# Two-layer streaming encoder: the second layer (mLSTM) with DMA transposes, norm scales in the weights, queries by chunk, and another order

## The chip, the cores and the metric

The kernel runs on the eight cores of one Trainium2 chip. Each core takes one of the eight prompt streams (4096 frames) and one of the eight sample streams (32 frames), with all the weights. The cores exchange nothing. The metric is the device time in microseconds (us) of the slowest core.

## What is computed

Each layer is `x + rmsnorm(mixer(rmsnorm(x)))` on rows of 1024 values. Layer 0 is a pooling mixer beside a banded attention; the change doesn't touch it. Layer 1 is an mLSTM with four heads of 256 values, in chunks:

```python
proj = h @ w_in                       # q, k, v, o, z of 1024 columns each, and 8 gates
m_t = max(inter, max(dmat)); a = exp(inter - m_t)
s   = (q k^T) * exp(dmat - m_t)
num = a * (C q) + s v                 # the read-out of the state C, and the chunk's own part
den = a * (n q) + sum(s)
h   = num / max(|den|, exp(-m_t))
C_new = decay * C + (v * wgt)^T k     # the update, one matrix of 256x256 for each head
out = layernorm(h) * gain * sigmoid(o) * silu(z)
y   = out @ w_out
```

`w_in` has 1024 x 5128 values, `w_out` 1024 x 1024. The input norm has a scale for each of the 1024 columns (`norm_pre`), and the head norm too (`gain`). Matrix products run on bf16 operands and add in fp32.

## The kernel before

The program is written by hand, engine by engine. `l0_order` and `l1_order` write one list of steps for each layer, and each engine's function (`pe1` for TensorE, `act1` for ScalarE, `dve1` for VectorE, `pool1` for GpSimd, `sp1` for SyncE, which issues the DMAs) walks through that list and does its part of each step. So the list sets the order on all five engines, and each of them works strictly in that order. Semaphores, counted by `Sig`, join them; `Banks` keeps the book of the PSUM banks and says what has to be emptied before a bank is filled again. Layer 1 starts when layer 0 has ended on all engines.

Layer 1 works on chunks of 128 frames: first the sample chunk `"s"` (32 rows), then chunks 0 to 31 of the prompt. Four chunks make a tile. Its work for one chunk is:

- `ld`, `sq`, `h`: rows of x are loaded (`xr`), ScalarE sums the squares, GpSimd takes the root, ScalarE writes the scaled rows `h` in bf16.
- `hT`: TensorE transposes `h` (8 blocks of 128x128, L1379), and VectorE copies them from PSUM to `hT` times the norm scale (`scaled_T`, L1626).
- `k`, `v`, `o`, `z`: two products of 128x512 each, with 8 matmuls (L1405); a step `lead` issues the first four matmuls of one, and the step of its own name the last four, so that short steps fall into its middle. `q` is made once for a tile, in the transposed form and 8 steps, with all 512 frames of the tile moving. `gate` too is made for a tile.
- `g1` to `g4`: the chain of the gates for a tile, over ScalarE, VectorE and TensorE (`gT`, L1432, in the bank `pS`), 1 to 4 products after `gate`. Its result `gsb` scales `v`, `Cb` and `Cf`.
- `kT`: TensorE transposes `ktok`, ScalarE copies (L1546).
- `S`: q times k in the bank `pS`; VectorE masks it into `St` (L1734).
- `ro`: two halves (two heads each) in the two banks `pR`: four matmuls with the state `Cb` and two with `St` and `wv`. `ln` (VectorE, from L1746 to L1762), a power on GpSimd (L1844) and `ln2` (L1768) make the numbers of the head norm, `hc` (ScalarE, L1596) applies them and empties `pR`.
- `upd`: 8 matmuls (L1470), each into the one bank `pU`, and each added to the state `Cf` by VectorE (L1792) before the next may write. `cb` makes the bf16 copy `Cb` of a head for the next chunk.
- `outm` (VectorE, L1777), `outT` (TensorE L1379, VectorE L1626 with the gain), `out`: two products. `y` (VectorE, L1802) and `rms` (GpSimd: a scaling L1860 and the sum with x, L1864) finish the rows, SyncE stores them.

Chunk c's loop also holds the read-out, update and norm of the chunk before (`p`) and the output of the one before that (`pp`). The projections, `hT`, `kT`, `outT` and the state's way in and out share four banks `pD` in rotation.

All the weights of layer 1 (`W1`, `Wg`) are loaded by GpSimd's queue at the start of the layer, from fp32 to bf16: gates, k, o, z, v, q, out. `fence` at the end of a layer waits for all semaphores.

## Time and profile before

| | us |
|---|---|
| median of three runs | 2324.82 |
| lowest and highest of the three | 2320.38 and 2325.71 |
| the profiled execution | 2321.06 |
| its span, first to last instruction, slowest core (7) | 2319.5 |
| the spans of the eight cores | 2292.1 to 2319.5 |
| busy on core 7: TensorE | 1699.6 (73% of the span) |
| VectorE | 1095.0 (47%) |
| ScalarE | 869.3 (37%) |
| GpSimd | 500.5 (22%) |

The mean granted TensorE clock of the span is 0.870 of full speed on core 7 (0.868 to 0.876 on the eight). The busy time of an engine is the time in which an instruction of it is under way; neighbouring matmuls overlap, so that the duration of one says more than its share. Layer 0 takes the first 1046 us, then the weights of layer 1 arrive, and from about 1150 us on the profile repeats with each tile of four chunks, until the last chunk's steps at 2266 us. All the rows are of core 7.

### The profile page before, as it was taken

To read this page: it belongs to the slowest core of one execution; us is meant where nothing else is said; L and a number is where in the kernel's file an instruction comes from. 1 tells how busy PE (TensorE), PEld (TensorE's weight loads), DVE (VectorE), ACT (ScalarE), POOL (GpSimd) and SP (SyncE) were. 2 spreads that over 40 slices of the span, in tenths; PEclk is the share of its full clock that TensorE was granted. 3 is DMA by queue.
4 is the path that set the end of the run, shared out by engine and by line. 5 is a ranking of instruction groups with operands and counts; after the bars stand their busy time and mean duration, and the time that the engine had idled before them with its cause. 6 is when DMAs were issued, how large, how long until landed. Compare 5 with 4: busy or idle time off the path is not lost.

```text
span 2319.5 us, 30137 instructions; the slowest of 8 cores (2292.1 to 2319.5 us)
## 1 busy us (share of the span) xinstructions
PE 1699.6 (73%) x9201; PEld 777.4 (34%) x9201; DVE 1095.0 (47%) x2105; ACT 869.3 (37%) x1451; POOL 500.5 (22%) x595
## 2 busy tenths in 40 slices
PE   0487787877878787540588788888878888788884
PEld 0232232323323232230234343444444444344431
DVE  0155444544455545410236555464655646556463
ACT  0343343443434333320344443444444444443331
POOL 1021222221212212111002212221212212212222
PEclk9998888988988898765789898898989998899996
DMA  9311203121211111129801111111111101111011
GB/s 156 92 31 28 91 19 91 35 75 46 64 64 55 60 60 46 55 63 158 148 30 49 55 37 46 37 55 46 55 37 46 55 28 55 46 37 37 19 42 59
DMA packets 53485, 134.04 MB, mean 58 GB/s; under 512 B 7853, under 2 KB 19909, under 8 KB 53330
## 3 DMA queue, kind: packets, MB, share of 16 engines
q1 hardware_dynamic: 36530, 109.96, 14.7%
q0 software_dynamic: 16800, 22.17, 6.5%
q8 instruction: 79, 1.29, 0.2%
q14 instruction: 76, 0.62, 0.1%
HBM read 116.06 MB, written 38.21 MB: 67 GB/s over the span
## 4 chain that ended last, share of the span: by engine, by line
PE 34%; DVE 12%; issue 4%; DMA 1%; ACT 1%; another core or an unknown queue 1%; POOL 1%; DVEq 0%; SPq 0%; ACTq 0%; POOLq 0%
PE pD L1405 26%; DVE ln L1758 2%; DVE outm L1777 2%; PE pD L1379 2%; PE pU L1470 2%; DVE hT L1626 1%; PE pR L1457 1%; DMA ysb<-sn 1%; PE pS L1432 1%; DVE Cf L1792 1%; PE pR L1462 1%; DVE wv L1713 1%; DVE tz L1722 1%; DVE bs L1748 1%
## 5 line engine op out<-in xcount | busy, mean ns | idle before, releaser
L1405 PE MATMUL pD<-W,hT 128*128 128x512 bf16 (+1 forms) x2112 | 573.1, 417 | 4.7 <-ACT ktok L1508 2.6
L654 PE MATMUL pD<-hT,W 128*128 128x512 bf16 x1280 | 310.9, 397 | 2.6 <-ACT tA L805 1.5
L1405 PEld LDWEIGHTS pD<-W,hT 128*128 128x128 bf16 (+1 forms) x2112 | 216.5, 105 | 248.6 <-issue 78.2
L876 ACT ACTIVATE ex<-pS 128x1024 bf16<-128x1024 f32 (+3 forms) x156 | 154.4, 990 | 197.6 <-PE pS L709 197.0
L669 PE MATMUL pD<-W,mixedT 128*128 128x512 bf16 (+1 forms) x528 | 148.3, 435 | 80.7 <-DVE ysb L996 39.5
L1078 DVE TENSOR_TENSOR ex<-ex,E 128x512 bf16<-128x512 bf16 (+2 forms) x156 | 82.7, 533 | 258.4 <-ACT ex L876 257.7
L1792 DVE SCALAR_TENSOR_TENSOR Cf<-Cf,gsb,pU 128x257 f32<-128x257 f32 x264 | 126.8, 480 | 142.7 <-PE pU L1470 141.2
L654 PEld LDWEIGHTS pD<-hT,W 128*128 128x128 bf16 x1280 | 122.3, 101 | 166.5 <-issue 45.2
L1470 PE MATMUL pU<-wv,ktok 128*128 128x257 bf16 (+1 forms) x264 | 80.2, 304 | 114.7 <-DVE Cf L1792 114.7
L1405 PE MATMUL pD<-hT,W 128*128 128x512 bf16 (+1 forms) x576 | 118.8, 359 | 18.9 <-DMA W<-w1in 18.9
L1596 ACT ACTIVATE hc<-pR,ln 128x256 f32<-128x256 f32 (+1 forms) x132 | 66.8, 557 | 174.7 <-DVE ln L1768 174.7
L1405 PE MATMUL pD<-W,outT 128*128 128x512 bf16 (+1 forms) x528 | 129.9, 387 | 1.5 <-DVE outT L1626 1.5
L977 DVE RECIPROCAL rr<-pDn 128x512 f32<-128x512 f32 x32 | 107.4, 3357 | 35.6 <-PE pDn L728 35.4
L723 PE MATMUL pN<-ex,Vr 128*64 128x512 bf16 (+1 forms) x480 | 67.2, 335 | 70.6 <-DVE mixedT L985 45.9
L1508 ACT ACTIVATE ktok<-pD 128x512 bf16<-128x512 f32 (+1 forms) x66 | 39.2, 595 | 207.2 <-PE pD L1405 207.2
L1584 ACT ACTIVATE Cb<-Cf,gsb 128x514 bf16<-128x514 f32 x132 | 93.9, 716 | 43.9 <-DVE gsb L1703 43.9
L1836 POOL TENSOR_SCALAR ms<-ms 128x1 f32<-128x1 f32 (+1 forms) x33 | 7.4, 225 | 462.5 <-ACT junk L1519 462.4
L1713 DVE TENSOR_TENSOR wv<-pD,gsb 128x512 bf16<-128x512 f32 (+1 forms) x66 | 45.6, 691 | 127.6 <-PE pD L1405 127.6
L669 PEld LDWEIGHTS pD<-W,mixedT 128*128 128x128 bf16 (+1 forms) x528 | 53.1, 108 | 157.2 <-issue 120.8
L1860 POOL TENSOR_SCALAR ysb<-ysb,prs 128x1024 f32<-128x1024 f32 (+1 forms) x33 | 94.5, 2863 | 49.2 <-DVE ysb L1802 44.1
L648 PE MATMUL pD<-identb,h 128*128 128x128 bf16 (+1 forms) x264 | 21.5, 229 | 113.4 <-ACT h L832 92.7
L812 ACT ACTIVATE junk<-pD 128x512 bf16<-128x512 f32 (+1 forms) x66 | 39.4, 597 | 173.2 <-PE pD L669 173.2
(205 smaller groups left out, 2588.8 us busy)
## 6 DMA issues: line engine op xcount, KB each, us to landing
xr<-xp SPq DMA_DIRECT2D x32, 512.0 KB, 3.9
xq<-xp SPq DMA_DIRECT2D x32, 512.0 KB, 4.5
x1d<-xq SPq DMA_DIRECT2D x32, 512.0 KB, 2.9
xr<-x1d SPq DMA_DIRECT2D x32, 512.0 KB, 3.3
xq<-x1d SPq DMA_DIRECT2D x32, 512.0 KB, 4.0
yp<-xq SPq DMA_DIRECT2D x32, 512.0 KB, 2.9
W<-w1in POOLq DMA_DIRECT2D x5, 2048.0 KB, 58.8
W<-w0in POOLq DMA_DIRECT2D x6, 1024.0 KB, 35.3
```

The source lines that it names most:

```text
L654: i = e.matmul(out=out, lhsT=W0[:, kc, co:co + 128], rhs=rhs[:, kc, :], start=kc == 0, stop=kc == 7)
L669: i = e.matmul(out=bank(key)[0:nt, :], lhsT=chunk(kc), rhs=W0[:, kc, 3072 + hf * 512:3584 + hf * 512], start=kc == 0, stop=kc == 7)
L723: e.matmul(out=pN[r0:r0 + 64, i0 * 128:i1 * 128], lhsT=Vr[:, blk, hp * 128 + r0:hp * 128 + r0 + 64], rhs=ex[:, b, hh, i0 * 128:i1 * 128], ...
L876: e.activation(out=ex[:, b, :, c0:512], in_=pS[:, :, c0:512], func=AF.Exp, scale=0.125).then_inc(*S["a_exp"].tick(s[1:]))
L977: e.reciprocal(out=r, in_=pDn[:, 0:n]).then_inc(*S["v_nrm"].tick("rc", m, hp))
L1078: e.tensor_tensor(out=x, in0=x, in1=t, op=ALU.mult).then_inc(*S["v_PT"].tick(s[1:]))
L1405: i = e.matmul(out=out, lhsT=lhs, rhs=rhs, start=kc == 0, stop=kc == 7)
L1470: e.matmul(out=pU[:, 0:257], lhsT=ktok[0:nt, sl3(c), n * 128:(n + 1) * 128], rhs=wv[0:nt, sl3(c), n // 2, :], start=True, stop=True).then_ ...
L1584: e.activation(out=Cb[:, hh, :, :], in_=Cf[:, hh, :, :], func=AF.Copy, scale=gsb[:, par(tile_of(c)), k:k + 1]).then_inc(*S["a_C"].tick("cb ...
L1713: e.tensor_tensor(out=wv[0:nt, sl3(c), 2 * hf:2 * hf + 2, 0:256], in0=ring(s)[0:nt, :].rearrange("p (h k) -> p h k", h=2), in1=G[:, 2 * hf ...
L1792: e.scalar_tensor_tensor(out=Cf[:, hh, cc, :], in0=Cf[:, hh, cc, :], scalar=gsb[:, par(tile_of(c)), k:k + 1], in1=pU[:, 0:257], op0=ALU.mu ...
L1860: e.tensor_scalar(out=y, in0=y, scalar1=b, scalar2=None, op0=ALU.mult).then_inc(*S["g_res"].tick("scale1", c))
```

## The change

Layer 1 gets another list of steps and other buffers; layer 0 is the same.

- `hT`, `kT` and `outT` are no longer made by TensorE. SyncE issues three DMA transposes for each chunk, from SBUF to SBUF (128x1024 bf16, 256 KB). 24 matmuls and three copies from PSUM for each chunk go away.
- The norm scales `norm_pre` and `gain` are multiplied into the weights by VectorE, once (step `ws`: 8 instructions for each of k, q, v, o, z, out and the gates). The loads come in the order k, q, v, o, z, out.
- `q` is made for one chunk: two steps of 32 matmuls with 128 frames moving, in place of eight steps of 8 with 512 for each tile. `hT` keeps six chunks.
- `upd` has two banks (`pU`, by the parity of the step), and comes in pairs between whole products. `lead` is gone. `pS` is gone: `S` and `gT` use the four banks in rotation. `Cb` is double.
- `gate` of a tile is made in the last chunk before it; `gT` comes 8 products after it rather than 3.
- The second half of `ro` comes after q, v and the first output product, rather than after z, out, out and o. Rows are loaded and normed five chunks ahead, rather than four.
- At the end the state's transposes (`ctr`) come ahead of the last two products.

```diff
-            for n, name in ((1, "g1"), (2, "g2"), (3, "gT"), (4, "g4")):
-                after(n, (name, s[1]))
+            if s[1] == "s":
+                for name in ("g1", "g2", "gT", "g4"):
+                    put((name, "s"))
+            else:
+                for n, name in ((1, "g1"), (2, "g2"), (8, "gT"), (9, "g4")):
+                    after(n, (name, s[1]))
...
+    def chunk(n):
+        c = CHUNKS[n]
+        gate = [("gate", tile_of(CHUNKS[n + 1]))] if n + 1 < len(CHUNKS) and n % 4 == 0 else []
+        out = [("xq", CHUNKS[n - 2]), ("out", CHUNKS[n - 2], 0), ("out", CHUNKS[n - 2], 1)] if n >= 2 else []
+        nxt = n + 1 < len(CHUNKS)
+        seq = [("k", c, 0)]
+        if n == 0:
+            seq = [("ws", "k")] + seq
+        seq += have(n - 1, ("S",))
+        seq += have(n + 5, ("sq",))
+        seq += [("k", c, 1)]
+        seq += have(n - 1, ("ro", 0), ("ln", 0))
+        seq += have(n + 5, ("h",)) + have(n + 7, ("ld",))
+        seq += [("q", c, 0)]
+        seq += gate
+        seq += have(n - 1, ("ln2", 0), ("hc", 0))
+        seq += have(n - 1, ("upd", 0), ("upd", 1))
+        seq += [("q", c, 1)]
+        seq += have(n - 1, ("upd", 2), ("upd", 3))
+        seq += [("v", c, 0)]
+        seq += (have(n, ("cb", 0)) + have(n, ("cb", 1))) if n >= 2 else []
+        seq += [("v", c, 1)]
+        seq += out[:2]
+        seq += have(n - 1, ("ro", 1), ("ln", 1))
+        seq += out[2:]
+        seq += have(n - 1, ("ln2", 1))
+        seq += [("o", c, 0)]
+        seq += have(n - 1, ("hc", 1))
+        seq += have(n - 1, ("upd", 4), ("upd", 5))
+        seq += [("z", c, 0)]
+        seq += have(n - 1, ("upd", 6), ("upd", 7))
+        seq += [("o", c, 1)]
+        seq += (have(n, ("cb", 2)) + have(n, ("cb", 3))) if n >= 2 else []
+        seq += have(n - 1, ("outm",)) + have(n - 1, ("outT",))
+        seq += [("z", c, 1)]
+        return seq
...
-            hT = sb1("hT1", [128, 8, 512], BF16)
-            qT = sb1("qT1", [128, 8, 512], BF16)
+            hT = sb1("hT1", [128, 6, 8, 128], BF16)
+            qT = sb1("qT1", [128, 2, 8, 128], BF16)
...
-            Cb = sb1("Cb", [128, 4, 2, 257], BF16)
+            Cb = sb1("Cb", [128, 2, 4, 2, 257], BF16)
...
-            pS = ps1("pS1", [128, 512])
             pR = ps1("pR1", [128, 2, 512])
-            pU = ps1("pU1", [128, 512])
+            pU = ps1("pU1", [128, 2, 512])
...
+                    if kind == "q":
+                        c, hf = s[1:]
+                        nt = rows_of(c)
+                        need_free(s)
+                        has_hT(c)
+                        weights(kind)
+                        for f4 in range(4):
+                            fc = 4 * hf + f4
+                            for kc in range(8):
+                                i = e.matmul(out=ring(s)[:, f4 * 128:f4 * 128 + nt], lhsT=W1[:, kc, fc * 128:(fc + 1) * 128], rhs=hT[:, sl6(c), kc, 0:nt],
+                                             start=kc == 0, stop=kc == 7)
+                        i.then_inc(*S["pe_bank"].tick(s))
+                    elif kind == "gate":
+                        r = s[1]
+                        nt = rows_of(tile_chunks(r)[0])
+                        need_free(s)
+                        weights(kind)
+                        for j, c in enumerate(tile_chunks(r)):
+                            has_hT(c)
+                            for kc in range(8):
+                                i = e.matmul(out=ring(s)[0:36, j * 128:j * 128 + nt], lhsT=Wg[:, kc, :], rhs=hT[:, sl6(c), kc, 0:nt], start=kc == 0, stop=kc == 7)
+                        i.then_inc(*S["pe_bank"].tick(s))
...
-                        e.matmul(out=pU[:, 0:257], lhsT=ktok[0:nt, sl3(c), n * 128:(n + 1) * 128], rhs=wv[0:nt, sl3(c), n // 2, :], start=True,
+                        e.matmul(out=pU[:, n % 2, 0:257], lhsT=ktok[0:nt, sl3(c), n * 128:(n + 1) * 128], rhs=wv[0:nt, sl3(c), n // 2, :], start=True,
                                  stop=True).then_inc(*S["pe_upd"].tick(c, n))
...
-                        if back(c, 1) is not None:
-                            q.wait_ge(*S["pe_ro"].at(back(c, 1), hh // 2))
+                        if back(c, 2) is not None:
+                            q.wait_ge(*S["pe_ro"].at(back(c, 2), hh // 2))
                         k = 32 + 4 * in_tile(c) + hh
-                        e.activation(out=Cb[:, hh, :, :], in_=Cf[:, hh, :, :], func=AF.Copy, scale=gsb[:, par(tile_of(c)), k:k + 1]).then_inc(*S["a_C"].tick("cb", c, hh))
+                        e.activation(out=Cb[:, sl2(c), hh, :, :], in_=Cf[:, hh, :, :], func=AF.Copy, scale=gsb[:, par(tile_of(c)), k:k + 1]).then_inc(*S["a_C"].tick("cb", c, hh))
...
+                    if kind == "ws":
+                        what = s[1]
+                        if what == "gate":
+                            q.wait_ge(*S["d_w1g"].at(1))
+                        else:
+                            q.wait_ge(*S["d_w1" + what].at(0))
+                        for kc in range(8):
+                            w = Wg[:, kc, :] if what == "gate" else W1[:, kc, COL[what]:COL[what] + 1024]
+                            gain = gml_t[:, kc:kc + 1] if what == "out" else gpre_t[:, 1, kc:kc + 1]
+                            i = e.tensor_scalar(out=w, in0=w, scalar1=gain, scalar2=None, op0=ALU.mult)
+                        i.then_inc(*S["v_w"].tick(what))
                     elif kind == "g1":
...
+                    elif kind == "h":
+                        c = s[1]
+                        nt = rows_of(c)
+                        q.wait_ge(*S["a_h"].at("l1", c))
+                        if back(c, 6) is not None:
+                            q.wait_ge(*S["pe_bank"].at("z", back(c, 6), 1))
+                        if back(c, 2) is not None:
+                            q.wait_ge(*S["d_hT%d" % sl2(c)].at("l1", back(c, 2)))
+                        e.dma_start_transpose(out=hT[:, sl6(c), :, 0:nt], in_=h[0:nt, sl2(c), :]).then_inc(*S["d_hT%d" % sl2(c)].tick("l1", c))
+                    elif kind == "kT":
+                        c = s[1]
+                        nt = rows_of(c)
+                        q.wait_ge(*S["a_bank"].at("k", c, 1))
+                        if back(c, 2) is not None:
+                            q.wait_ge(*S["pe_S"].at("S", back(c, 2)))
+                            q.wait_ge(*S["d_kT%d" % sl2(c)].at(back(c, 2)))
+                        e.dma_start_transpose(out=kT[:, sl2(c), :, 0:nt], in_=ktok[0:nt, sl3(c), :]).then_inc(*S["d_kT%d" % sl2(c)].tick(c))
+                    elif kind == "outT":
+                        c = s[1]
+                        nt = rows_of(c)
+                        q.wait_ge(*S["v_out"].at(c))
+                        if back(c, 1) is not None:
+                            q.wait_ge(*S["pe_bank"].at("out", back(c, 1), 1))
+                        if back(c, 2) is not None:
+                            q.wait_ge(*S["d_oT%d" % sl2(c)].at(back(c, 2)))
+                        e.dma_start_transpose(out=outT[:, :, 0:nt], in_=outm[0:nt, :]).then_inc(*S["d_oT%d" % sl2(c)].tick(c))
```

**TensorE, one chunk in the middle of a tile, from `S` to the read-out.** Before:

```order
L1446 MATMUL pS<-qT,kT 128x128 x8
L1379 MATMUL pD<-identb,h 128x128 x8
L1405 MATMUL pD<-W,hT 128x512 x8
L1379 MATMUL pD<-identb,outm 128x128 x8
L1405 MATMUL pD<-W,hT 128x512 x8
L1379 MATMUL pD<-identb,ktok 128x128 x8
L1457 MATMUL pR<-Cb,qT 128x257 x4
L1462 MATMUL pR<-wv,St 128x257 x2
L1405 MATMUL pD<-W,hT 128x512 x8
L1405 MATMUL pD<-W,outT 128x512 x4
L1470 MATMUL pU<-wv,ktok 128x257
```

The same place in the changed kernel, up to the second half of the read-out:

```order
L1401 MATMUL pD<-qT,kT 128x128 x8
L1369 MATMUL pD<-W,hT 128x512 x8
L1411 MATMUL pR<-Cb,qT 128x257 x4
L1416 MATMUL pR<-wv,St 128x257 x2
L1348 MATMUL pD<-hT,W 128x128 x32
L1424 MATMUL pU<-wv,ktok 128x257 x2
L1348 MATMUL pD<-hT,W 128x128 x32
L1424 MATMUL pU<-wv,ktok 128x257 x2
L1369 MATMUL pD<-W,hT 128x512 x16
L1379 MATMUL pD<-W,outT 128x512 x8
L1411 MATMUL pR<-Cb,qT 128x257 x4
L1416 MATMUL pR<-wv,St 128x257 x2
```

The three groups of 8 transposes (`identb`) are gone, the queries (`pD<-hT,W`, 32 matmuls of 128 columns) stand in each chunk, the updates `pU` come in pairs, and between `S` and the first `pR` one product is left.

**SyncE's queue, one chunk.** Before:

```order
L1907 DMA yp<-xq 128x1024 [waits s_g_res]
L1901 DMA xq<-x1d 128x1024 [waits s_d_y0]
L1880 DMA xr<-x1d 128x1024 [waits s_a_h]
```

After:

```order
L1831 DMA_TRANSPOSE hT<-h 128x8x128 [waits s_a_h,s_pe_bank,s_d_hT1]
L1815 DMA xr<-x1d 128x1024
L1839 DMA_TRANSPOSE kT<-ktok 128x8x128 [waits s_a_bank,s_pe_S,s_d_kT0]
L1862 DMA xq<-x1d 128x1024 [waits s_d_y0]
L1868 DMA yp<-xq 128x1024 [waits s_g_res]
L1848 DMA_TRANSPOSE outT<-outm 128x8x128 [waits s_v_out,s_pe_bank,s_d_oT1]
```

The queue was three plain transfers long; now each transpose stands between two others and waits for its source in that order.

**SyncE's queue at the start of the layer, from the constants (`bgc`) to the sample's state (`sC`, `sn`).** Before:

```order
L1887 DMA bgc<-bgate 4x1 x2
L1880 DMA xr<-x1d 128x1024 [waits s_a_h]
L1890 DMA xq<-sC 128x2x256 x4
L1891 DMA ysb<-sn 8x128
L1892 DMA mall<-sm 4x1
```

After:

```order
L1822 DMA bgc<-bgate 4x1 x2
L1831 DMA_TRANSPOSE hT<-h 128x8x32 [waits s_a_h]
L1815 DMA xr<-x1d 128x1024
L1831 DMA_TRANSPOSE hT<-h 128x8x128 [waits s_a_h]
L1815 DMA xr<-x1d 128x1024
L1831 DMA_TRANSPOSE hT<-h 128x8x128 [waits s_a_h,s_d_hT0]
L1815 DMA xr<-x1d 128x1024
L1831 DMA_TRANSPOSE hT<-h 128x8x128 [waits s_a_h,s_d_hT1]
L1815 DMA xr<-x1d 128x1024
L1831 DMA_TRANSPOSE hT<-h 128x8x128 [waits s_a_h,s_d_hT0]
L1815 DMA xr<-x1d 128x1024
L1851 DMA xq<-sC 128x2x256 x4
L1852 DMA ysb<-sn 8x128
```

The loads of the state, for which the layer's first matmuls on TensorE with `identf` wait, now stand behind the rows and transposes of five chunks.

## Rows read from the trace of the kernel before

**Rows 1.** Busy by stage: length, busy us (instructions) of PE, PEld, DVE, ACT, POOL, clock, DMA.
```profile
1270.00:1400.00 130.00, 108.22 (x574) 54.38 (x571) 73.35 (x176) 54.40 (x96) 33.65 (x36) 0.90 0.14 48
```

**Rows 2.** Timeline, TensorE: chunk 0 begins, and the first step after the last chunk.
```profile
1150.43 1.89 PE L1405 MATMUL pD<-W,hT 128*128 128x512 bf16 x8
...
2265.76 1.06 PE L1446 MATMUL pS<-qT,kT 128*128 128x128 bf16 x8
```

**Rows 3.** Waits of TensorE, 1250 to 2250 us: us in total, times, longest.
```profile
PE pU L1470 <- DVE Cf L1792: 93.2, 51, 2.9
...
PE pS L1432 <- DVE ddg L1688: 46.8, 7, 6.7
...
PE pD L1379 <- DVE outm L1777: 31.2, 29, 1.3
```

**Rows 4.** Timeline, TensorE, steady part: start, us, engine, line, tiles, count.
```profile
1333.18 1.89 PE L1405 MATMUL pD<-hT,W 128*128 128x512 bf16 x8
1334.90 0.27 PE L1470 MATMUL pU<-wv,ktok 128*128 128x257 bf16 x1
...
1354.06 0.61 PE L1379 MATMUL pD<-identb,ktok 128*128 128x128 bf16 x8
1354.50 0.61 PE L1457 MATMUL pR<-Cb,qT 128*128 128x257 bf16 x4
1354.95 0.39 PE L1462 MATMUL pR<-wv,St 128*128 128x257 bf16 x2
```

**Rows 5.** TensorE in stretches of 4 us: length, busy (instructions), granted clock, DMA.
```profile
1446.00:1450.00 4.00, 3.50 (x18) 1.00 0.00 0
1450.00:1454.00 4.00, 0.00 (x0) 0.74 0.43 131
...
1458.00:1462.00 4.00, 4.00 (x16) 0.50 0.00 0
```

**Rows 6.** Timeline: the first instruction on TensorE after that stop.
```profile
1456.18 3.54 PE L1432 MATMUL pS<-identf,AC 4*128 4x4 f32 x16 [6.69 <-DVE ddg L1688]
```

**Rows 7.** Timeline, GpSimd, VectorE and TensorE around 1425 us.
```profile
1423.17 2.34 POOL L1864 TENSOR_TENSOR xq<-ysb,xq 128x1024 f32<-128x1024 f32 x1
...
1423.37 2.15 DVE L1758 TENSOR_TENSOR ln<-ln,gsb 128x2 f32<-128x2 f32 x1
...
1426.72 0.27 PE L1470 MATMUL pU<-wv,ktok 128*128 128x257 bf16 x1 [2.86 <-DVE Cf L1792]
```

**Rows 8.** Groups of instructions by shape, VectorE, 1250 to 2250 us.
```profile
L1626 DVE TENSOR_TENSOR outT<-pD,gml_t 128x1024 bf16<-128x1024 bf16 x29 | 35.5, 1225 | 28.0 <-PE pD L1379 28.0
```

**Rows 9.** Timeline, VectorE: first and last step of a read-out half (ln, ln2).
```profile
1442.34 0.16 DVE L1746 COPY ln<-pR 128x2 f32<-128x2 f32 x1 [1.69 <-PE pR L1462]
...
1445.10 0.16 DVE L1768 SCALAR_TENSOR_TENSOR ln<-mv,ln 128x2 f32<-128x2 f32 x1 [0.17 <-POOL ln L1844]
```

**Rows 10.** DMA issues: KB each, median us from issue to landing.
```profile
xr<-x1d SPq DMA_DIRECT2D x32, 512.0 KB, 3.3
...
C_p<-hc SPq DMA_DIRECT2D x4, 256.0 KB, 2.8
...
Vr<-cv POOLq DMA_DIRECT2D x1, 512.0 KB, 11.7
```

**Rows 11.** Timeline, SyncE and TensorE, start of the second layer.
```profile
1060.71 8.25 SPq L1890 DMA_DIRECT2D xq<-sC  x4
...
1098.54 3.65 PE L1483 MATMUL pD<-identf,xq 128*128 128x128 f32 x16 [58.32 <-DMA ysb<-sn]
...
1141.88 1.87 PE L1405 MATMUL pD<-hT,W 128*128 128x32 bf16 x64 [18.93 <-DMA W<-w1in]
```

**Rows 12.** Line L1880, the loads of rows, 1040 to 1300 us.
```profile
DMA to landing us min/median/max: 3.2/3.9/26.9
```

**Rows 13.** Groups of instructions by shape, VectorE, before 1100 us.
```profile
L1008 DVE CAST E<-ysb 128x1024 bf16<-128x1024 f32 x2 | 1.3, 690 | 3.2 <-DMA ysb<-mask 3.2
L1037 DVE TENSOR_TENSOR E<-E,ysb 128x1024 bf16<-128x1024 bf16 x1 | 1.2, 1218 | 0.0
```

286 lines of the change are left out of this document (80 added, 206 removed).

## The prediction

> **What bounds the kernel now.** I read the table by stages first. In the second layer TensorE is busy for 108 of 130 us, at a mean granted clock of 0.90, while VectorE has 73 and ScalarE 54 us of work [rows 1]: TensorE sets the pace, but it neither works all the time nor at full clock. The period comes from the timeline: chunk 0 starts at 1150.43 and the steps behind chunk 31 at 2265.76, so 32 chunks take 1115.3 us, **34.85 us each** [rows 2].
>
> The list of waits, over 1000 us or 29 chunks, tells what TensorE waits for [rows 3]: the state update on VectorE before the one bank `pU` is free, 93.2 us or 3.2 for each chunk; the gate chain, 46.8 or 1.6 (once for each tile); `outm` before its transposes, 31.2 or 1.1. Together 5.9 us.
>
> The timeline gives TensorE's prices at full clock [rows 4]: a product of eight 128x512 matmuls 1.72 us from start to start (0.215 each), eight blocks of 128 columns 0.44, four of 257 columns 0.45 (0.11 each). A chunk has ten products (17.2), its share of the queries (16 matmuls, 3.4) and gates (0.4), 24 transposes and 8 matmuls of `S` (1.8), 20 matmuls of 257 columns (2.2), and a quarter of `gT`, 1.0 with its last two matmuls, at the slow clock [rows 6]. That is 26.1 us. What is left, 34.85 - 26.1 - 5.9 = 2.9 us, is the clock: it is 1.00 until TensorE stops for 6.69 us at the gate chain, and 0.50 (1.2 GHz) for some us behind that [rows 5, 6].
>
> One stop in each chunk hides behind the name `Cf`: VectorE's tiny L1758 takes 2.15 us beside a sum of GpSimd (L1864, 2.34 us) and ends just after it, and TensorE's next update starts after 2.86 us of idleness [rows 7].
>
> **TensorE's work after.** Ten products 17.2. The queries are 64 matmuls with 128 columns; at the 0.055 us of a block [rows 4] 3.5, where they were 3.4. Gates 0.4, `S` 0.4, read-out and update 2.2. `gT` becomes half as many entries for the transposing form; its price lies between nothing and the 1.0 of before, I take 0.55. Sum **24.3 us**; the 24 transposes were 1.3 of it. Row and rule differ on the queries: eight blocks, each with its own weights, step at 0.055 us, and 64 weight loads with 32 columns moving take 1.87 us [rows 4, 11]. The Trainium skill (TensorE: Matmul & The Clock Gate, Back-to-back issue gap) gives about 81 ns for a matmul of 128 columns in a stream of load and matmul pairs; by that the queries would cost 1.7 us more in each chunk and the gain would be some 53 us smaller.
>
> **The waits after.** `outm`: gone from TensorE's queue; in its place stands the wait of `out` for the DMA. In the new list `outT` is issued about 2.5 us into a chunk and needed at about 12 (k, S, k, read-out, q, updates, q, updates, v, v): a cover of 9 us. `kT` and `hT` have 20 us and more. VectorE loses both scaled copies, 1.2 us each [rows 8], 2.4 of its some 19 us for a chunk.
>
> Updates: two banks and pairs. VectorE does `ln`, `ln2` and only then the sums of the first pair. From the first step of `ln` to the last of `ln2` it is 2.9 us [rows 9]; with signals 3.2, the first sum (0.48) is done at 3.7 and the second at 4.2. TensorE has between half 0 and the third update two halves of q and a pair, 3.8 us. So the fourth waits: 0.5 us. The second four have `ln` hidden under `out` and `o`: 0. Bounds 0 and the 3.2 of before.
>
> `St`: only one product, 1.7 us, is left between `S` and the read-out that uses it. VectorE has `zg` and `outm` (1.2 us) in front, both with two operands in SBUF, as L1758 has, and GpSimd's sum now falls about there. Nearest row 2.15 us lost [rows 7]; most of it is covered by the product, I take 0.5. Bounds 0 and 2.2.
>
> Gates: `gT` comes 8 products behind (14 us), where the chain took 3 products and 6.69 us of waiting; that stop goes [rows 6]. But VectorE's some 5 us of scans stand in its queue before `v`, with sums and `wv` behind them: 2 us for a tile, 0.5 for a chunk (0 to 1.7).
>
> Sum 1.5. The clock fell only behind stops of some us; with the loss in proportion to the waits, 2.9 x 1.5 / 5.9 = 0.8. For waits that I do not see (one rotation of four banks now holds `S` too) 1.0, from 0 to 3. So 24.3 + 1.5 + 0.8 + 1.0 = **27.6 us** for a chunk, and 32 x (34.85 - 27.6) = **232 us less**.
>
> **The transposes themselves** are in no row. From below: a plain 256 KB store lands after 2.8 us; from above: the slowest DMA away from the weights, 512 KB with a change of type, 11.7 us [rows 10]. I take 5: nearest is the plain 512 KB load (3.3), and a transpose moves half of the bytes in smaller pieces. At 5 all three are covered. They also stand in SyncE's queue, where `kT` waits behind a load and `outT` behind the store, which waits for GpSimd; the store's turn comes just before `outm` is done, so it costs nothing while transposes take under 9 us.
>
> **The start.** TensorE began with the sample's state: its load was issued at 1060.71 and TensorE began at 1098.54, 38 us in the shadow of the weights; what then limited was the fifth weight (1141.88, after a wait of 18.93) [rows 11]. Now that load stands behind the rows of five chunks, two in flight, each landing within 3.2 to 26.9 us [rows 12]: two in a row to 1085 or 1119, then the state at 1115 to 1157; I take 1135. Then VectorE scales each weight with 8 instructions of 1024 columns: 0.69 us each for a copy of that width, 1.22 for a product of two tensors [rows 13], so 5.5 to 9.8 us for each of k, q, v, o, z, in turn. The sample chunk's 24 us of TensorE work run behind that. Chunk 0 starts at some 1135 + 24 + 16 = 1175 where it was 1150: **+25**, bounds 0 and +80 (the gates of tile 0 also need four transposed chunks there).
>
> **The end** took 54 us from 2265.76 on [rows 2]. The state's way out goes under the last transpose, and two transposes at 5 us stand on the path where TensorE's transposes and their copies stood: **-5**, bounds -15 and +10.
>
> Total -232 + 25 - 5 = -212. The profiled execution took 2321.06 us, 3.8 under the median 2324.82, so 2109 for such an execution and **2113 us** for the median.
>
> **The rivals.**
> - *VectorE's queue binds* (0.20). All its steps are in order, it feeds every bank of `v`, `z`, `out`, `S` and `pU`, and it has to do nearly the same work in 79% of the time. If half of the old waits for it stay (1.6) and `St` costs its 2.2, with the clock loss halved (1.5) and 1.0 unseen, a chunk takes 30.6: 136 less, +20: about 2209.
> - *Transposes too slow: slower than before* (0.09). On one queue, three a chunk, beside three plain transfers of 3.3 us. If they exclude each other the limit is (34.85 - 9.9) / 3 = 8.3 us each; at 10 us a chunk takes 39.9: +162 + 20, about 2507. For it: the upper row of 11.7. Against: that DMA changes the type, which no transpose does. The Trainium skill (VectorE: DVE Perf Modes, The three transpose paths) lists 1309 ns for a 128x128 block by DMA, eight of which are 10.5 us; by that it would be 41.3 us a chunk and 2550. No run here shows it so far.
> - *Transposes in between* (0.05): 10 us each but beside the plain ones, 30 to 33 us a chunk: 2175 to 2270.
> - *The start* (0.06): state and four chunks come only behind the weights, +80: 2168 or more.
> - *The gate chain still stops TensorE* (0.02): `gT` waits again, 1.6 and its clock 1.5 a chunk come back: 2212.
>
> **How the numbers follow.** My forecast has 0.55, with 26 to 29.5 us for a chunk: 2060 to 2175. A chunk near TensorE's bare 24.3 plus 1.2, 2045, has 0.02. The range 2055 to 2240 holds the first rival, the start and most of the middle case, and leaves out the slow transposes and the best case. No change (within 0.3%, which is about what a measurement of this kernel can tell) would need transposes at just 8 us: 0.01. Faster 0.90, slower 0.09.
>
> **What would show it.** Right: TensorE's clock near 0.97 in the steady part, waits for `Cf` under 1 us a chunk, no wait at `gT`, transposes landing within 9 us, 27 to 28 us between the starts of two chunks. Wrong: `out` waiting for the DMA of `outT` (transposes), TensorE waiting for `St` or for banks of VectorE by more than 2 us a chunk (first rival), chunk 0 starting after 1200 (start).

## The result, and the profile after

The changed kernel takes **2074.6 us** (median of 8 runs, 2068.9 to 2079.1); the kernel before took 2322.0 in the same comparison. The ratio is **0.893, with a 95% interval of 0.892 to 0.895**: 10.7% faster. Forecast were 2113 us, in a range of 2055 to 2240. Runs in which the cores of one die or of both showed a lower granted clock than the other runs are left out of all comparisons below, and for e9, whose profiled run had one such die, the rows are those of core 5 on the other die.

The profiled execution took 2075.8 us, its span is 2074.2 on core 0, the slowest. As in [rows 2], the time of a chunk comes from the timeline of TensorE: the first row is the first product of chunk 0 (`S` of the sample chunk comes right after it), the second the `S` behind chunk 31:

```profile
1193.90 1.67 PE L1369 MATMUL pD<-W,hT 128*128 128x512 bf16 x7 [0.16 <-issue]
...
2018.48 0.61 PE L1401 MATMUL pD<-qT,kT 128*128 128x128 bf16 x8
```

So 32 chunks take 824.6 us, **25.8 us each**, where they took 34.85. The whole difference of the spans, 2319.5 - 2074.2 = 245.3, is then: chunks -290.7, chunk 0 starting at 1193.90 rather than 1150.43, +43.5, and the end 55.7 us rather than 53.7, +2.0.

The +43.5 hides something that the change doesn't touch. Layer 0 ends at another time on each core and in each execution, and the slowest core is mostly one on which it ended late. The first load of layer 1, before and then after:

```profile
1049.78 0.31 SPq L1880 DMA_DIRECT2D xr<-x1sd  x1
```

```profile
1042.48 0.31 SPq L1815 DMA_DIRECT2D xr<-x1sd  x1
```

Layer 1 began 7.3 us earlier. From this load to chunk 0 the changed kernel takes 151.4 us where the old one took 100.7, so the start itself is 50.8 us longer. A start of chunk 0 that is compared between two single profiles holds such a difference too.

In the steady part TensorE hardly stops. Here are the stages (length, busy us of PE, PEld, DVE, ACT, POOL, granted clock, DMA share, GB/s) and the complete list of TensorE's waits over these 750 us, which are 29 chunks:

```profile
1250.00:1500.00 250.00, 243.13 (x1788) 142.29 (x1807) 170.16 (x424) 132.81 (x235) 82.54 (x85) 0.99 0.39 94
1500.00:1750.00 250.00, 240.36 (x1761) 140.31 (x1782) 172.32 (x432) 137.55 (x246) 87.29 (x90) 0.99 0.38 92
1750.00:2000.00 250.00, 243.17 (x1732) 139.94 (x1752) 169.53 (x419) 121.37 (x223) 82.95 (x79) 0.99 0.31 76
```

```profile
engine line waited for: us in total, times, longest us
PE pU L1424 <- DVE Cf L1727: 14.5, 8, 2.0
```

TensorE is busy for 97% of the time at a clock of 0.99; before it was 83% at 0.90 [rows 1]. Of the 5.9 us of waits in each chunk [rows 3] 0.5 are left, and all of that is in the chunk that makes the gates. There VectorE does its scans in the stretch where it would do the sums, and `y` after that. The timeline of TensorE in such a chunk:

```profile
1296.23 1.89 PE L1369 MATMUL pD<-W,hT 128*128 128x512 bf16 x7
1300.15 0.66 PE L1424 MATMUL pU<-wv,ktok 128*128 128x257 bf16 x2 [2.03 <-DVE Cf L1727]
1300.67 3.17 PE L1369 MATMUL pD<-W,hT 128*128 128x512 bf16 x8
1303.77 0.95 PE L1389 MATMUL pD<-identf,AC 4*128 4x4 f32 x8
1304.59 0.37 PE L1391 MATMUL pD<-ddg,ones 4*128 4x16 f32 x2
```

Two things are to be seen. `gT` (L1389, L1391) has no wait any more, in place of 6.69 us [rows 6]. And after the stop of 2.03 us the next product takes 3.17 us where its neighbours take 1.89: the granted clock falls from 1.00 to 0.50 for most of it (0.64 in the mean from 1300 to 1304). That happens in five of seven tiles here, so that a chunk with gates takes 29.2 or 30.8 us, and a plain one 24.2.

The transposes as DMAs (issues with the median us to landing, 1250 to 2000), and SyncE's queue, where each holds the queue for 1.23 us:

```profile
outT<-outm SPq DMA_TRANSPOSE x30, 3.1
kT<-ktok SPq DMA_TRANSPOSE x30, 4.4
hT<-h SPq DMA_TRANSPOSE x25, 3.1
```

```profile
1517.26 1.24 SPq L1831 DMA_TRANSPOSE hT<-h  x1
1519.32 1.23 SPq L1839 DMA_TRANSPOSE kT<-ktok  x1
```

The start, read from SyncE's queue:

```profile
1056.42 10.96 SPq L1831 DMA_TRANSPOSE hT<-h  x1
...
1111.54 9.42 SPq L1831 DMA_TRANSPOSE hT<-h  x1
1121.00 1.92 SPq L1815 DMA_DIRECT2D xr<-x1d  x1
1122.95 13.21 SPq L1851 DMA_DIRECT2D xq<-sC  x4
1136.21 4.11 SPq L1852 DMA_DIRECT2D ysb<-sn  x1
1140.36 1.08 SPq L1853 DMA_DIRECT2D mall<-sm  x1
```

and what that does on VectorE and then on TensorE:

```profile
1150.14 0.18 DVE L1613 TENSOR_TENSOR AC<-AC 4x32 f32<-4x32 f32 x1 [37.93 <-DMA mall<-sm]
...
1157.32 6.42 DVE L1583 TENSOR_SCALAR W<-W,gpre_t 128x1024 bf16<-128x1024 bf16 x16
...
1169.89 3.26 DVE L1583 TENSOR_SCALAR W<-W,gpre_t 128x1024 bf16<-128x1024 bf16 x8
```

```profile
PE pD L1389 <- DVE ddg L1631: 82.4, 1, 82.4
...
PE pD L1369 <- DVE W L1583: 15.4, 3, 8.0
```

The transposes that take 1.23 us later hold the queue for some 10 us each while the weights arrive: of the 65 us from 1056 to 1121 the four of them take 40, and for 21 more the queue waits for rows that are still loading. Then the state's own loads hold it for 18.4, and the last piece, `sm`, is there at 1150. The scalings cost 3.3 us for each weight (8 instructions of 0.41), and TensorE waits 15.4 us for them in all, in three pieces.

### The profile page after: what moved, and what is told of

The parts are those of the page before. It is cut to its first block and busy times, and to the rows that moved or that the text cites. A ratio compares the mean times of both kernels' runs of the same rounds, so it can differ in the third digit from the quotient of the medians.

```text
span 2074.2 us, 31855 instructions; the slowest of 8 cores (2035.2 to 2074.2 us)
## 1 busy us (share of the span) xinstructions
PE 1560.5 (75%) x9928; PEld 772.3 (37%) x10071; DVE 1048.7 (51%) x2095; ACT 835.2 (40%) x1409; POOL 511.1 (25%) x595
## 3 DMA queue, kind: packets, MB, share of 16 engines
q1 hardware_dynamic: 138770, 135.33, 23.9%
## 5 line engine op out<-in xcount | busy, mean ns | idle before, releaser
L1369 PE MATMUL pD<-W,hT 128*128 128x512 bf16 (+1 forms) x2040 | 484.8, 385 | 19.6 <-DVE W L1583 15.4
L607 PE MATMUL pD<-hT,W 128*128 128x512 bf16 x1243 | 301.6, 393 | 7.2 <-issue 3.6
L1369 PEld LDWEIGHTS pD<-W,hT 128*128 128x128 bf16 (+1 forms) x2112 | 205.8, 99 | 242.9 <-issue 29.7
L607 PEld LDWEIGHTS pD<-hT,W 128*128 128x128 bf16 x1280 | 121.5, 100 | 163.7 <-issue 40.3
L1779 POOL TENSOR_TENSOR ln<-ln,nhalf 128x2 f32<-128x2 f32 (+1 forms) x66 | 46.1, 699 | 453.3 <-DVE ln L1705 453.3
L1727 DVE SCALAR_TENSOR_TENSOR Cf<-Cf,gsb,pU 128x257 f32<-128x257 f32 x264 | 115.4, 479 | 42.4 <-PE pU L1424 41.6
L1348 PE MATMUL pD<-hT,W 128*128 128x128 bf16 (+1 forms) x2112 | 126.7, 218 | 0.0
L1348 PEld LDWEIGHTS pD<-hT,W 128*128 128x128 bf16 x2112 | 121.2, 98 | 2.7 <-issue 0.9
L765 ACT ACTIVATE junk<-pD 128x512 bf16<-128x512 f32 (+1 forms) x66 | 39.4, 597 | 170.0 <-PE pD L622 170.0
L1720 DVE TENSOR_TENSOR outm<-hc,sg 128x1024 bf16<-128x1024 f32 (+1 forms) x33 | 105.1, 3183 | 1.4 <-ACT hc L1538 1.4
L1116 POOL TENSOR_TENSOR xq<-ysb,xq 128x1024 f32<-128x1024 f32 x32 | 75.1, 2345 | 120.4 <-DMA xq<-xp 61.8
L1548 ACT ACTIVATE junk<-pD 128x512 bf16<-128x512 f32 (+1 forms) x66 | 39.2, 594 | 149.5 <-PE pD L1379 148.1
```

Source lines behind the costliest of these rows:

```text
L607: i = e.matmul(out=out, lhsT=W0[:, kc, co:co + 128], rhs=rhs[:, kc, :], start=kc == 0, stop=kc == 7)
L1348: i = e.matmul(out=ring(s)[:, f4 * 128:f4 * 128 + nt], lhsT=W1[:, kc, fc * 128:(fc + 1) * 128], rhs=hT[:, sl6(c), kc, 0:nt], start=kc == 0 ...
L1369: i = e.matmul(out=ring(s)[0:nt, :], lhsT=hT[:, sl6(c), kc, 0:nt], rhs=W1[:, kc, co:co + 512], start=kc == 0, stop=kc == 7)
L1720: e.tensor_tensor(out=outm[0:nt, :], in0=hc[0:nt, :], in1=sg[0:nt, sl3(c), :], op=ALU.mult).then_inc(*S["v_out"].tick(c))
L1727: e.scalar_tensor_tensor(out=Cf[:, hh, cc, :], in0=Cf[:, hh, cc, :], scalar=gsb[:, par(tile_of(c)), k:k + 1], in1=pU[:, cc, 0:257], op0=AL ...
```

## The experiments

Where a row of the table says "S to S", it is the time from S of the sample chunk to the last S, in the profile of each kernel's slowest core (e9: core 5): 1113.5 us before and 822.2 after. It leaves layer 0, the start and the end out. On the eight cores of the changed kernel it is 818.4 to 822.2, so differences of 4 us say nothing.

| kernel | runs, us | S to S, us | plain chunk, us | chunk with gates, us |
|---|---|---|---|---|
| before | 2314 to 2334 | 1113.5 | 27.5 to 30 | 52.8 (with all queries) |
| changed | 2068.9 to 2079.1 | 822.2 | 24.2 | 29.2 or 30.8 |
| e1 one bank | 2223.8, 2225.2 | 970.0 | 28.5 | 34 to 38 |
| e2 gates soon | 2112.4 to 2116.8 | 860.7 | 24.2 | 35 to 36 |
| e3 TensorE transposes | 2065.8, 2076.2 | 844.2 | 25.1 | 30.2 |
| e4 more transposes | 2075.1 to 2081.0 | 823.9 | 23.9 to 25.1 | 28.9 to 30.9 |
| e5 VectorE load | 2116.2 to 2125.2 | 860.5 | 24.3 or 25.9 | 30.6 to 33.8 |
| e6 read-out near | 2079.4 to 2083.7 | 831.1 | 24.4 | 29.3 or 32.5 |
| e7 state first | 2053.5 to 2063.5 | 820.5 | 24.2 | 29.2 or 30.8 |
| e8 both ends | 2039.3 to 2051.4 | 819.9 | 24.2 | 29.2 or 30.8 |
| e9 three undone | 2225.8 to 2240.7 | 1007.4 | 28.9 | 39.5 |
| e10 y later | 2051.9, 2058.7 | 806.5 | 23.9 | 28.6 |
| e11 start again | 2034.3, 2038.3 | 824.3 | 24.2 | 29.2 or 30.8 |
| e12 best | 2024.2 to 2038.2 | 813.2 | 23.9 | 28.6, one 31.8 |

### e1: one bank for the updates

```diff
-            banks.fill(s, ("upd", s[2] % 2))
+            banks.fill(s, ("upd", 0))
...
-                        e.matmul(out=pU[:, n % 2, 0:257], ...
+                        e.matmul(out=pU[:, 0, 0:257], ...
```

> The changed kernel, but all eight updates of the state go through one PSUM bank again, in the same order. Theory A (the second bank carries a large part of the gain): the second update of each pair has to wait for VectorE's sum of the first, and the first pair also for ln and ln2, which end 3.7 us after the read-out where TensorE has one half of q (1.8 us) ahead. That is 2 us for the first pair, 0.7 to 0.9 for each of the others, 4.6 us a chunk, and some clock behind it: 30 to 31 us a chunk in place of 25.8, 2075 + 150 = about 2225. Theory B (the order alone, with whole products between the pairs, gave the gain): 1 us a chunk or less, about 2105.

Measured: 2224 us, 147.9 us more from S to S, 4.6 a chunk, the size that theory A gave. Two of the four pairs of a plain chunk, in TensorE's timeline:

```profile
1486.98 0.27 PE L1424 MATMUL pU<-wv,ktok 128*128 128x257 bf16 x1 [1.86 <-DVE Cf L1727]
...
1489.97 0.27 PE L1424 MATMUL pU<-wv,ktok 128*128 128x257 bf16 x1 [0.81 <-DVE Cf L1727]
```

The other two wait for 0.82 and 0.80, so a plain chunk loses 4.3 us, with the clock staying near full (0.96 to 1.00 by stage). Of the three parts that were undone alone, the second bank is the largest. But its worth hangs on the pairs: where the updates stood one by one, as in the kernel before, one bank cost 3.2 us a chunk [rows 3]; with pairs it costs 4.3.

### e2: the gate chain close behind the gates

```diff
-                for n, name in ((1, "g1"), (2, "g2"), (8, "gT"), (9, "g4")):
+                for n, name in ((1, "g1"), (2, "g2"), (3, "gT"), (4, "g4")):
```

> The changed kernel, but gT comes 3 products behind the gates and g4 4, as in the kernel before. Theory A: the chain over ScalarE and VectorE takes as long as before, some 12 us where three products give 5.3, so TensorE stops 6.7 us once in a tile and loses its clock for some us after it: 8 x (6.7 + 4) = 86 us, about 2160, with a wait of PE at L1389 in the list. Theory B: the chain is quicker in the new order and the later place is worth little, under 2 us a tile, about 2090.

Measured: 2112 to 2117, between the two theories, 38.6 us more from S to S. The stop is there in nearly its old length:

```profile
PE pD L1389 <- ACT AC L1514: 43.2, 7, 6.2
```

but of the 10.7 us a tile that I had, 4.8 came: in the same kernel the wait of 2.03 us for `Cf` is gone (0.3 us is left in 750), since VectorE has its scans done while TensorE stands (TensorE from 1290.6 to 1296.7, the scans and what follows them from 1290.2 to 1296.0). So moving `gT` trades a stop of 6.2 us for one of 2.0.

### e3: the three transposes on TensorE again

`hT`, `kT` and `outT` become steps of TensorE (8 blocks each into a bank of the four) with a copy by VectorE or ScalarE; the DMA transposes go. The weights stay scaled, so the copies need no factor.

```diff
+                    elif kind == "outT":
+                        q.wait_ge(*S["v_out"].at(s[1]))
+                        transposes(s, outm[0:rows_of(s[1]), :], rows_of(s[1]), "pe_oT")
...
+        seq += have(n - 2, ("outT",))
         seq += [("q", c, 0)]
```

> The changed kernel, but hT, kT and outT are made by TensorE and copied from PSUM by VectorE and ScalarE again, placed well in the new order (outT two products later than the DMA has it); no DMA transposes. Theory A (the DMA transposes are worth only TensorE's 24 transposes, 1.3 us a chunk, and a few short waits for banks): 27.1 to 28 us a chunk, +45 to +70 for the chunks, while the start gets shorter by some 20 us since SyncE's queue is free for the state's load: 2100 to 2125. Theory B (the waits that the transposes made, outm and the banks, come back, some 4 us a chunk more): 2220 or more.

Measured: 2065.8 and 2076.2, the same as the changed kernel. From S to S it is 22.1 us longer (a plain chunk takes 0.9 more, one with gates no more), and that is given back at the start, where S of the sample chunk stands at 1166.41 rather than 1196.32, with layer 1 beginning at nearly the same moment (1043.6 and 1042.5). Theory A had the direction of both, with 45 to 70 us and 20. TensorE's waits, 1250 to 2000:

```profile
PE pU L1445 <- DVE Cf L1772: 6.6, 7, 2.0
PE pD L1390 <- DVE hT L1609: 5.2, 6, 0.9
```

No wait for `outm` (it stood for 31.2 us in [rows 3]). TensorE makes these transposes here too, only two products later in the list, so the old wait came from their place. **What the title names first, the DMA transposes, brings nothing in total**, as the change places them: their 22 us are spent at the start.

### e4: six more transposes in each chunk

```diff
+                            q.wait_ge(*S["d_e"].now())
+                            e.dma_start_transpose(out=spare[:], in_=W1[:, b, 1024:1536]).then_inc(*S["d_e"].tick(count[0]))
```

> The changed kernel, with two further DMA transposes of 128x512 (to a spare buffer, each waiting for the one before) behind each of the three of a chunk, from chunk 6 on. Theory A (the queue has the slack that the prediction gave it: up to 8.3 us each): each of the three places now takes some 6 to 7 us of SyncE's queue, 20 of 25.8, all still in time, and the time is the same within 0.3%. Theory B (the transposes stand close to the path already): out waits for outT, over 1 us a chunk, 2105 or more.

Measured: 2075.1 to 2081.0, the same within 0.3%. From S to S it is 823.5 to 828.9 on the eight cores, some 6 us more than in the changed kernel in the mean, so the 6 transposes cost at most 0.2 us a chunk. SyncE's queue was held for 5.71 us by one such pair, and the DMA engines were busy for 51% of the time rather than 36%:

```profile
1509.03 1.37 SPq L1861 DMA_TRANSPOSE outT<-outm  x1
1510.49 5.71 SPq L1817 DMA_TRANSPOSE spare<-W  x2
```

The cover that the prediction gave the transposes is real: three places of 5 to 7 us in 25.8.

### e5: more work for VectorE

```diff
+                    if kind in ("h", "outT") and s[1] != "s" and s[1] >= 6:
+                        for b in range(2):
+                            e.tensor_tensor(out=spare[:], in0=gpost_t[:, 0:512], in1=gpost_t[:, 512:1024], op=ALU.mult).then_inc(*S["v_x"].tick(kind, s[1], b))
```

> The changed kernel, with four further products of two 128x512 fp32 tensors on VectorE in each chunk from chunk 6 on (two in the step h, ahead of the first update's sums, two in the step outT, ahead of St), some 2.8 us of work a chunk, on top of its 17.5. Theory A (VectorE's queue is not what binds; TensorE's own work sets the 24.2 us of a plain chunk): the pair in outT is hidden, the pair in h delays the sums behind it by 1.4 us and TensorE waits for the second update of the first pair some 0.7 to 1.4 us: 2075 + 20 to 35 = 2095 to 2110. Theory B (VectorE's queue stands close to the path everywhere, the first rival of the prediction): the whole 2.8 us come on top and the clock falls, over 2150.

Measured: 2116 to 2125, 38.3 us more from S to S; over the 26 chunks from chunk 6 on that is 1.5 us a chunk for 2.96 us of work (1.47 and 1.49 for a pair). Between the two theories, nearer to A. The cause is in the list of waits:

```profile
PE pR L1417 <- DVE St L1683: 23.9, 16, 1.6
PE pU L1425 <- DVE Cf L1733: 21.0, 27, 2.0
```

Theory A had the pair ahead of `St` as hidden, and it was not: in three chunks of each four TensorE waits 1.48 to 1.55 us there, the whole length of the pair, so `St` has no slack. The pair ahead of the sums is the hidden one, nearly: `Cf` stood at 14.5 us without it. VectorE is not the bound, but in one place its queue stands right at TensorE's.

### e6: the second half of the read-out nearer

```diff
+        seq += have(n - 1, ("ro", 1), ("ln", 1))
         seq += [("v", c, 0)]
```

> The changed kernel, but the second half of the read-out comes behind the second half of q, three products earlier (before v and the first output product). Theory A (the distance matters, since hc of the first half has to empty the two banks): hc ends 4.3 us behind the read-out where TensorE arrives at about 4.6, so plain chunks lose nothing or some tenths, and ln on VectorE now stands ahead of wv: 2075 to 2090. Theory B (half 1 must be far): TensorE waits for hc over 1 us a chunk, 2110 or more.

Measured: 2079.4 to 2083.7, as theory A had it, 8.9 us more from S to S: 5.7 in the plain chunks (0.26 each) and 2.9 in seven chunks with gates (29.3 or 32.5). The latter is the clock: on six of the eight cores six of these seven take 29.3 to 29.7, and S to S is 823 to 824 there. The larger distance of the halves is worth little, 0.3 us a chunk.

### e7 and e8: the two ends

```diff
+    order.append(("in_s",))
     for n in range(5):
         order.extend(have(n, ("sq",)) + have(n, ("h",)) + have(n + 2, ("ld",)))
-    order.append(("in_s",))
```

> The changed kernel, but the loads of the sample's state stand ahead of the rows and transposes of the five chunks in SyncE's queue. Theory A (the start was late because the state was issued at 1123 behind four transposes that held the queue for 10 us each): TensorE begins with the sample chunk at about 1100 and chunk 0 is held by the fifth weight and its scaling, starting at 1155 to 1165 in place of 1194: 30 to 40 us less, about 2040. Theory B (the weights and the scaling on VectorE were the limit anyhow, or the rows of tile 0): chunk 0 starts after 1180 and the time is 2060 or more.

Measured: 2053.5, 2061.6 and 2063.5, some 13 us less in the middle one, where 35 were expected (2040). Chunk 0 starts at 1173, between the two theories. The state was there, but TensorE began only at 1131. VectorE's row and ScalarE's say why:

```profile
1128.84 0.21 DVE L1601 TENSOR_TENSOR_SCAN AC<-ones,Bt 4x32 f32<-4x32 f32 x1 [42.09 <-ACT Bt L1507]
```

```profile
1124.70 1.06 ACT L1469 ACTIVATE junk<-xr 128x1024 bf16<-128x1024 f32 x1 [13.63 <-DMA xr<-x1d]
...
1128.15 0.26 ACT L1504 ACTIVATE Bt<-pD,bgc 4x32 f32<-4x32 f32 x1
```

ScalarE's share of the sample's gates (L1504) stands in its queue behind the rows of five chunks, and the last of those are loaded beside the weights. One hold was taken away, and the next kept TensorE until 1131; e11 shows it beginning at 1093 without that one.

For e8 the end is changed as well:

```diff
-    put(("out", pp, 0))
     put(("ro", p, 0))
     order.append(("ln", p, 0))
-    put(("out", pp, 1))
-    for i in range(4):
+    for i in range(2):
         put(("upd", p, i))
+    put(("out", pp, 0))
...
-    for i in range(5):
-        put(("ctr", "p", i))
     put(("out", p, 0))
     put(("out", p, 1))
+    for i in range(2, 5):
+        put(("ctr", "p", i))
```

> As e7, and another end: behind the last chunk the first half of the read-out and two updates come before the output product that waits for outT, and of the state's way out two pieces come ahead of the last two output products, the other three behind them. Theory A: the wait of 6.2 us shrinks to some 2, the wait of 7.55 us for the state's copies goes, and the state's stores no longer wait for GpSimd's last rows: 9 to 12 us less than e7, about 2030. Theory B (the end is held by GpSimd and the last store either way): within 4 us of e7.

Measured: 2039.3 to 2051.4, in the median 17 us less than e7, and in the profile 42.6 us behind the last S rather than 56.1 (e7). In the changed kernel the last steps of TensorE wait as follows (2018 to 2075):

```profile
PE pD L1379 <- DMA outT<-outm: 7.6, 2, 6.2
PE pD L1379 <- ACT hc L1557: 7.6, 1, 7.6
```

The second is gone in e8. It came from SyncE's queue: the stores of `C_p` stood behind the store of the last rows but one, which waits for GpSimd, and ScalarE may not refill `hc`, which holds the state on its way out, before they have landed.

### e9: three parts undone together

The edits of e1, e2 and e3 in one kernel.

> The changed kernel with three parts undone together: one update bank (e1), gT and g4 3 and 4 products behind the gates (e2), transposes on TensorE (e3). From the first S to the last, the kernel before takes 1113.5 us and the changed one 822.2; alone, e1 added 147.9, e2 38.6 and e3 22.1 to that. Theory A (the three add up, and what is left is the order of steps and the queries by chunk): 822 + 209 = 1031 from S to S, and 2075 + 209 - 30 for the earlier start = 2254. Theory B (they aid each other, and the order is worth little without them): close to the kernel before, 2300 or more.

Measured: 2225.8 to 2240.7, and 1007.4 from S to S: 185.2 more than the changed kernel, where the three alone sum to 208.6. So they nearly add up, with 23 us counted twice. What still lies between this kernel and the one before is 106.1 us, 3.3 a chunk. TensorE's waits on core 5, 1250 to 2000, and the stage:

```profile
PE pU L1445 <- DVE Cf L1772: 80.5, 94, 1.6
PE pD L1410 <- DVE ddg L1676: 26.0, 5, 5.2
```

```profile
1500.00:1750.00 250.00, 212.49 (x1617) 124.35 (x1615) 141.13 (x364) 116.41 (x202) 66.81 (x72) 0.97 0.14 50
```

`Cf` and `ddg` are back as in [rows 3], at 3.4 and 1.3 us a chunk (over 24 chunks; 5.5 us more of the second kind are put down to ScalarE), but `outm` is not (1.1), and the granted clock is 0.97, not 0.90: the longest stop for `Cf` is 1.6 us where the kernel before had stops of 2.86 [rows 7]. By the prediction's working the clock cost 2.9 us of a chunk at 0.90; in proportion some 2.0 of them are gone at 0.97 (an estimate), so these two are most of the 3.3. That the list's order makes them is an inference from e3 and e9: no run put the old list on the new buffers, and neither the queries by chunk nor the two copies of `Cb` nor the earlier loads were undone alone.

### e10: y later

```diff
-            after(1, ("y",) + s[1:])
+            after(2, ("y",) + s[1:])
             if s[2] == 1:
-                after(1, ("rms", s[1]))
+                after(2, ("rms", s[1]))
```

> The changed kernel, with y and rms two products behind each output product rather than one. Theory A: in the chunk with the gates VectorE's two y (0.69 us each) stand ahead of the sums that TensorE waits for (2.03 us once a tile); that wait falls to some 0.6, 8 x 1.4 = 11 us less, about 2064; plain chunks stay at 24.2. Theory B (the output banks come free later and GpSimd's last sum now meets other VectorE work): same or slower, 2072 or more.

Measured: 2051.9 and 2058.7, 15.7 us less from S to S, more than theory A had and not by its reason: the wait of the gates' chunk only fell from 2.03 to 1.63 us. But no product behind it ran at half the clock (all 28.6), which with the shorter wait makes 11.7 us in seven chunks, and of each tile's three plain chunks two gained 0.3. The reason for the latter is on VectorE. `outm` in the changed kernel, beside GpSimd's sum:

```profile
1534.03 3.38 DVE L1720 TENSOR_TENSOR outm<-hc,sg 128x1024 bf16<-128x1024 f32 x1
```

```profile
1533.43 2.89 POOL L1799 TENSOR_TENSOR xq<-ysb,xq 128x1024 f32<-128x1024 f32 x1
```

and in e10, beside GpSimd's scaling:

```profile
1418.88 1.22 DVE L1720 TENSOR_TENSOR outm<-hc,sg 128x1024 bf16<-128x1024 f32 x1
```

```profile
1416.78 2.86 POOL L1795 TENSOR_SCALAR ysb<-ysb,prs 128x1024 f32<-128x1024 f32 x1 [1.33 <-DVE ysb L1737]
```

In the changed kernel all `outm` but the first two and the last took 3.38 us, which delays `St` behind it and TensorE's read-out by 0.24 us in most chunks; with GpSimd's sum moved out from under it, it takes 1.22. (The profile has another 8.8 us less ahead of the first S, where e10 moved nothing; in 6.1 of them layer 1 had simply begun earlier.)

### e11 and e12: the start again, and all together

```diff
+        if n == 2:
+            order.append(("ws", "gate"))
+            put(("gate", "s"))
...
         seq += [("o", c, 0)]
+        seq += late
```

> As e8, and the sample chunk's gates come after the rows of three chunks rather than five, and the gates of tile 0 later in the sample chunk (behind o). Theory A (in e7 and e8 ScalarE worked off the rows of five chunks, the last loaded behind the weights, before it came to the sample's gates at 1128, and TensorE stood idle till 1131): TensorE starts the state's transposes before 1110 and chunk 0 starts at 1155 to 1165 rather than 1173 (e7), 10 to 18 us less than e8: about 2030. Theory B (the fifth weight and its scaling hold chunk 0 anyhow): within 5 us of e8's 2044.

Measured: 2034.3 and 2038.3, 6 to 10 us less than e8's middle run. TensorE began at 1092.87 as expected, but then waited 29.2 us for ScalarE's `ktok`, behind the rows again:

```profile
PE pD L1376 <- ACT ktok L1465: 29.2, 2, 19.5
```

So S of the sample chunk came at 1165.94: as early as e3's, 30 us before the changed kernel's (4 of them because layer 1 began earlier), and no earlier. Theory A had chunk 0 at 1155 to 1165 and 10 to 18 us less.

> e11 and e10 together: the state first, the sample's gates behind three rows, the other end, and y and rms two products behind. Theory A (TensorE's own work sets the chunks, so the gains at the start, at the end and in the gates' chunk add up): e11's undisturbed 2036 less e10's 15.7 us from S to S, about 2020, with 23.9 us for a plain chunk and 28.6 for one with gates. Theory B (y later collides with the new start or end): 2030 or more.

Measured: **2026.8 us** in the median of six runs (2024.2 to 2038.2), ratio 0.873 with an interval of 0.871 to 0.875: 2.3% under the changed kernel, and 7 us short of theory A's 2020. The profiled run is the slowest of the six. Against e11's profile less 15.7 it has 19.7 us too many: layer 1 began 10.8 later, the end takes 46.3 us behind the last S where e11 had 42.5, and S to S is 4.6 longer, of which 3.2 are one chunk with gates at 31.8. There the clock fell behind the same short stop that cost nothing in e10:

```profile
1484.45 0.66 PE L1431 MATMUL pU<-wv,ktok 128*128 128x257 bf16 x2 [1.63 <-DVE Cf L1734]
1485.04 2.84 PE L1376 MATMUL pD<-W,hT 128*128 128x512 bf16 x8
```

## Why the prediction held, and where it missed

The total was inside its range partly by luck, since its errors have both signs: the chunks came out 58 us under the forecast, the start 18 and the end 7 above it. A chunk of 25.8 us lies outside the 26 to 29.5 of my forecast, between it and the case of 25.5 that had a chance of 0.02. With the start as forecast the time would have been some 2056, at the edge of the range.

- *The chunk: 27.6 forecast, 25.8 measured.* The direction and the mechanism were right, since the waits went away, the clock rose and TensorE's own work set the pace; the gain was 1.8 us larger than forecast. Of the terms, TensorE's own work was 24.3 and measured some 24.6: 23.9 for a plain chunk without waits (e10), 0.48 for the quarter of the gates (1.9 us) and 0.2 for `gT` (0.8 once in a tile; I had 0.55 a chunk). The waits were 1.5 and are 0.5. The clock was 0.8 (the formula gives 0.7) and is 0.2. And 1.0 stood for waits that I did not see: there were none in the steady part but 0.24 for `St`. The rest, some 8 us once or 0.26 a chunk, lies in the first chunks, where TensorE waits 4.2 us for the last scaled weight and 3.4 at other places. **The failed step is the sum of allowances**: I had put 1.0 for the unseen and taken clock loss in proportion to the waits, where only one stop in a tile is long enough to show any.
- *Updates.* I had the fourth waiting 0.5 us in each chunk. In plain chunks it does not: VectorE's second pair of sums ends with 0.1 to 0.2 us of delay. With one bank in place of two the pairs wait 4.3 us, as e1 shows.
- *The gates.* The forecast was 2 us for a tile from VectorE's scans, and it measured 2.03 (1250 to 2000: eight waits, 14.5 us). That term was right.
- *`St`.* The conflict with GpSimd came where I had expected it, and was larger on VectorE (3.38 us for 1.22) and smaller for TensorE (0.24 us rather than 0.5), since the product between covers it.
- *The transposes.* Taken at 5 us, they land in 3.1 to 4.4. The Trainium skill (VectorE: DVE Perf Modes, The three transpose paths) lists 1309 ns for a 128x128 block by DMA. Eight blocks landed here in 3.1 us, 0.39 each, so the trace does not bear out a sum of blocks. The rival of slow transposes fell, and e4 shows that even 5 to 7 us in each place would have cost at most 0.2 us a chunk.
- *The queries.* 32 matmuls of 128 columns step by 1.79 us, 0.056 each, as the rows said:

```profile
1515.72 1.95 PE L1348 MATMUL pD<-hT,W 128*128 128x128 bf16 x32
1517.51 0.38 PE L1424 MATMUL pU<-wv,ktok 128*128 128x257 bf16 x2
```

The Trainium skill (TensorE: Matmul & The Clock Gate, Back-to-back issue gap) gives about 81 ns for a matmul of 128 columns in such a stream; the trace does not agree with that here.

- *The start: +25 forecast, +43.5 measured.* I had the state in place at 1135 with bounds of 1115 and 1157; it was there at 1150, in an execution in which layer 1 began 7.3 us earlier, so counted as in the old one at 1157, the upper bound. **The step that failed is the queue**: I counted two loads of rows by their landing, to 1085 or 1119, and nothing for the transposes between them. Under the weights' stream each of four transposes held SyncE's queue for 10 us, and the state's loads were issued only at 1122.95; from there to the state it took 27 us, less than the 38 of before [rows 11]. The scaling was cheaper than I had it (3.3 us a weight rather than 5.5 to 9.8), but TensorE waits 15.4 us for it, about the 16 in my sum. The sample chunk's work took some 28 us rather than 24.
- *The end: -5 forecast, +2.0 measured.* The transposes did stand on the path at 3 us, but the state's stores behind GpSimd's rows in SyncE's queue cost 7.55 us that I had put under cover. e8 took them away.
- *VectorE's queue as the bound (the first rival).* Not so: TensorE's pace is its own, and e5's 2.96 us of further work cost 1.5. But the rival was not far off either: the half that stood ahead of `St` cost its whole length.

What the prediction did not ask is which part brings the gain. Undone one at a time, the second bank is worth 148 us, the later `gT` 39 and the DMA transposes 22 from S to S, less their 30 at the start. The rest, 106 us behind all three, is not taken apart: the new list is the likely cause, by e3's and e9's waits, but the queries by chunk and the other buffers changed with it.

## What to carry to other kernels

When a change is a bundle, price its parts apart: here the part that looks largest (24 matmuls and three copies less in each chunk) paid nothing in total, and of the parts that were undone alone one more PSUM bank paid the most. A pause of TensorE costs its own length and can cost the clock of what follows: 1.6 us more behind a stop of 2.03 us in about half of the tiles of the eight cores, and little in e1 behind four shorter stops a chunk (0.80 to 1.86 us, clock 0.96 to 1.00). So a long pause cut into pieces, or one moved under whole products, can be worth more than its length. And before loads are moved behind others in one queue, take the queue's price from the stretch where they will stand, not from the quiet one.
